# Unused identity transposes on TensorE before and between the first tiles of x

### What is the reference?

```python
def hybrid_layer(hid, norm_pre_w, w_in, conv_w, ...):     # hid: (1, 2048, 1024) f32
    u = rms_norm(hid, norm_pre_w)
    proj = jnp.einsum('bsd,de->bse', u, w_in)             # q, k, v, g, z, x/B/C, dt
    ...
    xbc = jax.nn.silu(causal_depthwise_conv(xbc, conv_w, conv_b))
    ...
    out = jnp.einsum('bse,ed->bsd', mix, w_out)
    return hid + rms_norm(out, norm_post_w)
```

### What does the change do?

TensorE transposes the identity against itself into a PSUM bank (number 7) that nothing reads, 24 times as soon as the constants are made, and 12, 6 and 12 times in front of the transposes of tiles 1, 2 and 3 of x. No other engine's work is changed.

```diff
+TURNS_BETWEEN = (12, 6, 12)
 DIAG = tuple((sc, lc) for sc in range(WT) for lc in range(sc // 2, LT))
...
+                def turn_ident(count):
+
+                    for _ in range(count):
+                        pe.transpose(ps[:, 7, 0:P], ident[:, :], ident[:, :])
+
                 pe.wait_ge(consts_made, 9)
+                turn_ident(24)
                 for what in PLAN.steps:
+                    if what[0] == "turn_u" and 0 < what[1] < len(TURNS_BETWEEN) + 1 and what[2] == 0:
+                        turn_ident(TURNS_BETWEEN[what[1] - 1])
                     if what == ("turn_u", 4, 0):
                         pe.wait_ge(rows_loaded, ROWS_ALL)
```

### What does the profiler show before the change?

How to read it: one execution, slowest core, us unless ns; L and a number is a source line. 1 busy time by engine, 2 the same in 40 slices (tenths; PEclk the granted TensorE clock), 3 DMA queues, 4 the chain that set the end, 5 groups by cost and what they waited for, 6 DMA issues and landing times.

```text
span 828.9 us, 11981 instructions; the slowest of 8 cores (822.6 to 828.9 us)
## 1 busy us (share of the span) xinstructions
PE 790.9 (95%) x4767; PEld 679.7 (82%) x4767; DVE 404.9 (49%) x668; ACT 358.8 (43%) x699; POOL 195.7 (24%) x146
## 2 busy tenths in 40 slices
PE   2889989999999999999999999999999999999797
PEld 2567788888888888888898989889898988988585
DVE  4696685656557656655442322324142232414554
ACT  5665544445355356355242333324242332424442
POOL 3682031302303213124312211222212122220200
PEclk9999999999999999999999999999999999999899
DMA  8440020101101101103322111212111021210971
GB/s 235 152 128 0 26 77 1 52 26 26 52 2 50 52 0 51 51 1 97 117 14 72 44 43 41 58 52 58 52 32 52 26 58 52 58 58 14 312 240 51
DMA packets 63998, 53.52 MB, mean 65 GB/s; under 512 B 4396, under 2 KB 57832, under 8 KB 63560
## 3 DMA queue, kind: packets, MB, share of 16 engines
q1 hardware_dynamic: 63432, 50.80, 21.8%
q0 software_dynamic: 512, 1.97, 0.6%
HBM read 49.75 MB, written 3.02 MB: 64 GB/s over the span
## 4 chain that ended last, share of the span: by engine, by line
PE 87%; DVE 5%; DMA 3%; SPq 1%; ACT 1%; POOL 1%; issue 1%; DVEq 0%; POOLq 0%; ACTq 0%
PE ps L1603 20%; PE ps L1605 20%; PE ps L1604 20%; PE ps L1787 3%; PE ps L1641 3%; PE ps L1624 2%; DVE conv_out L885 2%; PE ps L1761 2%; PE ps L1805 2%; DMA wo_raw<-in_w_out 2%; PE ps L1871 1%; PE ps L1873 1%; PE ps L1872 1%; PE ps L1715 1%; PE ps L1758 1%; PE ps L1760 1%
## 5 line engine op out<-in xcount | busy, mean ns | idle before, releaser
L1603 PE MATMUL ps<-u_hi,w_hi 128*128 128x512 f32 (+3 forms) x928 | 338.8, 365 | 1.1 <-POOL w_lo L756 1.1
L1605 PE MATMUL ps<-u_hi,w_lo 128*128 128x512 f32 (+3 forms) x928 | 329.1, 355 | 0.0
L1604 PE MATMUL ps<-u_lo,w_hi 128*128 128x512 f32 (+3 forms) x928 | 328.5, 354 | 0.0
L756 POOL TENSOR_TENSOR w_lo<-w_raw,w_hi 128x1024 fp32r<-128x1024 f32 x50 | 123.0, 2459 | 515.7 <-ACT w_hi L1244 515.7
L1605 PEld LDWEIGHTS ps<-u_hi,w_lo 128*128 128x128 f32 x928 | 175.5, 189 | 23.6
L1603 PEld LDWEIGHTS ps<-u_hi,w_hi 128*128 128x128 f32 x928 | 175.9, 190 | 22.2 <-issue 1.3
L1604 PEld LDWEIGHTS ps<-u_lo,w_hi 128*128 128x128 f32 x928 | 176.0, 190 | 20.5
L885 DVE SCALAR_TENSOR_TENSOR conv_out<-conv_in,taps,conv_out 128x512 f32<-128x512 f32 (+1 forms) x132 | 119.9, 908 | 15.3 <-ACT conv_out L1285 12.0
L1297 ACT ACTIVATE tanh<-conv_out 128x512 f32<-128x512 f32 (+1 forms) x44 | 26.4, 601 | 95.5 <-DVE conv_out L885 95.5
L1097 DVE CUSTOM_DVE_ANT_0 probs<-ps,front_masks 128x512 f32<-128x512 f32 x32 | 22.1, 692 | 88.3 <-PE ps L1761 88.3
L1244 ACT ACTIVATE w_hi<-w_raw 128x1024 fp32r<-128x1024 f32 x52 | 54.5, 1049 | 5.2 <-DMA w_raw<-in_w_in 5.0
(11 more groups left out here) (209 smaller groups left out, 1020.5 us busy)
## 6 DMA issues: line engine op xcount, KB each, us to landing
w_raw<-in_w_in SPq DMA_DIRECT2D x52, 512.0 KB, 3.9
wo_raw<-in_w_out SPq DMA_DIRECT2D x16, 512.0 KB, 18.1
x_tok<-in_x SPq DMA_DIRECT2D x14, 512.0 KB, 5.7
x_tok_last<-in_x SPq DMA_DIRECT2D x2, 512.0 KB, 7.7
front_masks<-in_masks SPq DMA_DIRECT2D x1, 1024.0 KB, 5.0
y_d<-y POOLq DMA_DIRECT2D x1, 1024.0 KB, 4.6
y_raw<-y_d SPq DMA_DIRECT2D x1, 1024.0 KB, 10.6
x_res<-in_x SPq DMA_DIRECT2D x1, 1024.0 KB, 22.0
```

What stands on the lines that cost most here:

```text
L756: pool.tensor_tensor(w_lo[t % LOW_RING][:, :, :], w_raw[t % LOW_RING][:, :, :], w_hi[t % HIGH_RING][:, :, :].bitcast(F32), ALU.subtract).t ...
L1603: pe.matmul(dst, hi[:, kk, :], u_of[kk], start=(kk == 0), stop=False)
L1604: pe.matmul(dst, hi[:, kk, :], u_of[KT + kk], start=False, stop=False)
L1605: last = pe.matmul(dst, lo[:, kk, :], u_of[kk], start=False, stop=(kk == KT - 1))
```

### How fast was the old version?

| what | value |
|---|---|
| time, median of 3 runs | 831.9 us (830.6 to 833.1) |
| profiled execution: its time | 830.63 us |
| profiled execution: span of its slowest core (core 7) | 828.9 us |
| spans of the 8 cores | 822.6 to 828.9 us |
| mean granted TensorE clock of the cores | 0.992 to 0.999 |
| TensorE (PE) busy | 790.9 us (95%) |
| VectorE (DVE), ScalarE (ACT), GpSimd (POOL) busy | 404.9, 358.8, 195.7 us |
| TensorE's share of the chain that ended last | 87% |

### Faster or slower?

The kernel now needs 0.78% more time.

| what | before | after |
|---|---|---|
| time, median of 7 runs | 832.61 us | 840.74 us |
| ratio, 95% interval | | 1.0078 [1.0062, 1.0094] |
| profiled execution: its time | 830.63 us | 840.74 us |
| span of its slowest core | 828.9 us (core 7) | 838.3 us (core 6) |
| spans of the 8 cores | 822.6 to 828.9 us | 822.8 to 838.3 us |

The kernel became 0.78% slower, and not on every core: core 2 still ends at 822.8 us.

A forecast was written before the change was run, and what follows sets the result against it. TensorE, 95% busy, was taken to set the end, though in front it waits. About 1.3 us gained if the clock holds, 0 to 0.4 us lost if not, gave 830.7 us, between 828.8 and 832.6 us.

The forecast's parts named there:

- Faster turns of tiles 0 to 3 alone bring nothing: Front, tiles 0 to 3: x's transfers, ScalarE and VectorE are the chain, so faster turns there alone gain nothing.
- 24 turns raise the clock before tile 0: Front, from 2.5 us: 24 turns of 0.24 us end by 8.3 us, before tile 0 at 9.5, and should raise the clock.
- Six chances in ten that the clock is still high behind the unfilled wait ahead of tile 4: Wait of 2.65 us before 25.48 us, which nothing fills: 6 in 10 that TensorE is still fast behind it.
- If the clock holds, the second half of tile 4 is turned 1.53 us earlier, of which some 1.3 us pass on: Tile 4's second half: turned 1.53 us earlier; through ScalarE's squares and GpSimd's weighing of next tiles about 1.3 us gained.
- The other side: Front at 1.2 GHz: 12 turns take 2.9 us, the wait is 1.98, tile 1 about 0.9 us late; 832.8 us.
- The sum: Whole kernel: about 1.3 us gained if the clock holds, 0 to 0.4 lost if not; likeliest 1 us or more, 0.15%.

### Why was the prediction wrong: the list became longer?

It said 830.7 us, between 828.8 and 832.6, most likely no change. The change measured 840.74 us, a ratio of 1.0078 [1.0062, 1.0094], and 1.0035 [1.0014, 1.0055] on another occasion.

The main cause is not what the turns do but that there are 107 more instructions in TensorE's list. They move the borders at which the list is loaded, and at about 430 us, 400 us behind the last added turn, half of the cores stop for 0.7 to 5.3 us in mid-work. On the slowest core the stop was 5.27 us; with the slow clock behind it, the work between two marks (the last sums of squares of the scan at 411 us, and TensorE's last wait for the attention's probabilities at 775 us) took 363.4 us instead of 356.2, which is 7.2 of the 9.4 us by which the span grew. Three measurements show that it is the length of the list:

- With no turns, and 107 idle instructions (waits on a semaphore that is long met) between the products of the scan, the kernel took 1.0032 [1.0016, 1.0047] and 4 of 8 cores had the stop. With the 107 where TensorE is idle in front it took 1.0066 [1.0045, 1.0087] and 2 of 8 had it.
- With all 54 turns, and the list made 256 longer instead of 107, it took 0.9991 [0.9981, 1.0001], and no core had it. There the piece of the list ahead of the stop came at the time of before (418.2 against 418.3 us; with the change, 414.6).
- In all, 16 of 32 cores stopped with 107 instructions more, and 0 of 40 with none or 256 more. The distance of the two marks was 356.1 or 356.2 us on every core that did not stop, and 357.0 to 364.0 on those that did.

That the length works through the borders of the loading is not shown as directly: it rests on 256 more being harmless and on the times at which the pieces come.

Of hardware, the trace shows 38 packets and 0.62 MB in the instruction queue, pieces of 16 KB. The Trainium skill has this on its page "Runtime: NRT & Kernel Launch", in the section on instruction fetch mechanics: refills of 16 KiB, 256 instructions, and "The cost of crossing a 16 KiB boundary is one DMA tail-bump, mostly hidden." The size agrees with the trace. The cost of a crossing as such no run here shows. With the borders moved by 107 instructions the stretch between the marks took up to 7.8 us more on half of the cores, and whether that is the cost of one border or of what it met there is open.

The steps of the prediction, one by one:

- *Faster turns of tiles 0 to 3 alone bring nothing.* Right as far as it was measured: with the turns and the list 256 longer the sums of squares came at 410.3 us (mean of the cores), before at 411.2, and single cores differ by more than 4 us. In the changed kernel itself they came at 412.6 and 412.7 us in two executions, 1.4 us late; a late transfer on one core is half of that once, the rest is not explained.
- *24 turns raise the clock before tile 0.* Right on all 8 cores: full clock is granted from 5.3 to 8.7 us on, ahead of tile 0. On the slowest core 24 turns took 5.24 us and the next 12 took 1.47 us, 0.22 and 0.12 us each, 1.2 and 2.4 GHz. The Trainium skill's page "TensorE: Matmul & The Clock Gate" says in Part 4 that full clock doesn't engage for TensorE's transpose mode; in these rows, which call the turns MATMUL, it did.
- *Six chances in ten that the clock is still high behind the unfilled wait ahead of tile 4.* Missed: it fell on all 8 cores. On the slowest core TensorE was busy for 1.50 us of the 5 us ahead of that tile, the granted clock went from 1.00 to 0.62 and then to 0.50, and four turns of tile 4 took 1.09 us as before.
- *If the clock holds, the second half of tile 4 is turned 1.53 us earlier, of which some 1.3 us pass on.* Not tested by the change, for the clock fell. What the experiments say of it is in its favour, but no proof. With the list made 256 longer in front, a kernel with 24 more turns ahead of tile 4 had that second half 3.0 us earlier than one with idle instructions there, and 2.5 us of it were still there at the sums of squares. With 24 more turns in the wait ahead of tile 4, and the list 256 longer, the clock held on 4 of 8 cores; these were the first to end (821.8 to 825.1 us). On the other four it had fallen, the 24 turns took 4.1 to 5.2 us and delayed tile 4, and the slowest core sets the time: 1.0017 [1.0004, 1.0029], against 0.9991 without those turns.
- *The other side: the clock is low in front, 12 turns take 2.9 us where the wait is 1.98 us, tile 1 comes 0.9 us late, 832.8 us.* The clock did fall there on 4 of 8 cores, and 12 turns took 2.06 to 2.52 us. Three of the four still waited 0.27 to 0.63 us for tile 1, and its mean over the cores is 13.8 us, before 13.9. So it cost nothing that shows.
- *The sum.* The step that failed. It had terms for what the turns do in front and none for the length of the list, which it put at nothing without a reason. That term was 0.35 and 0.78% with the turns, and 0.32 and 0.66% with idle instructions in their place. The row of the instruction queue and the count of new instructions were there to read it from as a risk.

What stays open. What holds TensorE in that stop: it resumed at about 434 us, and the next piece of its list was there only at 439.4, so a simple wait for the next piece is not it. One thing goes with the 107 more instructions on all 32 cores, those without the stop too: the piece that comes just ahead of it (414.6 us on the slowest core) comes 26 to 36 us behind the one before, where on the 40 others such a distance, at the same place of the work, is 19 to 24 us. In the stretch of the stop some packets of the weights' transfer (512 bytes each) took up to 2.4 us, where the middle one took 0.03; before it was up to 2.7 us. That the border needs to meet such traffic is a guess, and wasn't tried. No other length than 107 and 256 was tried. Nor is it shown why the loss was 0.78% once and 0.35% another time.

### What carries over to other kernels?

A change that adds instructions to an engine's list, even idle ones, shifts every later border of its loading, so a small difference can come from a place that the change never touched: compare the time between two late marks, on every core, before explaining it by the front. To measure what the added work does, add idle instructions between dense ones until the list is longer by 256, as here, and run the bare shift beside it. And work that is to fill a wait must fit into it at the low clock too: 24 turns were meant for a wait of 2.65 us, took 2.84 us at full clock and up to 5.2 us where it had fallen, and there they delayed what they were to speed up.

### What was unexpected of the hardware?

- A longer list can stop TensorE far behind the place where it grew: with 107 instructions more, one window of 8 us has 22 matmuls instead of 59, and ScalarE (6.84 us) and VectorE (5.72 us) waited for transposes whose completion came more than 6 us behind their modelled end. 16 of 32 cores had it. With the list as before or 256 longer, none of 40 did.
- A wait that is already met is not free where nothing overlaps it: 107 idle instructions of two such waits each, one behind the other, took 11.7 us, 0.11 us each. Spread between dense products they took nothing that the sums of squares show (411.6 us, before 411.2).
- The granted clock's column can read full while the engine is slow: before, the window of 25 to 30 us reads 1.00 while four turns took 1.09 us; after, the same pace reads 0.50. The duration of a known instruction tells the clock there, and the column doesn't.
